# Projection units, turned outputs and gates re-ordered in an eight-core hybrid decoder trunk, with four first PSUM banks and a chunk-paired first block

## The chip, the cores and the metric

The kernel runs on the eight cores of one Trainium2 chip. Each core computes one sequence of the batch of eight; the cores exchange nothing. The time is that of the slowest core, in microseconds (us). A core has five engines with instruction queues of their own: TensorE (PE; its weight loads are listed as PEld), VectorE (DVE), ScalarE (ACT), GpSimd (POOL) and SyncE (SP). Each works its queue in the order of the program, and they wait for each other by semaphores that the kernel names itself.

## What is computed

Two layers, each a token mixer and then a gated feed-forward with a causal convolution of width 3; RMS norms ahead of each, residual adds behind. The first mixer is a gMLP, the second block-sparse attention (MoBA). Cut to what the change touches:

```python
D_MODEL, SEQ, N_HEADS, MOBA_BLOCK, MOBA_TOPK = 1024, 2048, 8, 256, 3

def gmlp_mixer(h, w_in, v_gain, w_s, b_s, w_out):
    z = jax.nn.gelu(h @ w_in)                      # [u | v], 2048 columns each
    u, v = jnp.split(z, 2, axis=-1)
    v = rms_norm(v, v_gain)
    ...                                            # masked 128x128 mixing per chunk and group
    return (u * s) @ w_out

def moba_mixer(h, w_qkv, w_o):
    q, k, v = ...                                  # q and k with rotary positions
    k_mean = jnp.mean(kb, axis=3)                  # mean key of each block of 256
    gate = jnp.einsum('bhsd,bhnd->bhsn', q, k_mean)
    gate = jnp.where(past, gate, NEG_INF)
    _, sel = lax.top_k(gate, 3)                    # three past blocks per query
    # softmax over the selected blocks and the (causal) own block, times v
    return out @ w_o
```

## The kernel before

All activations stay in SBUF, turned (`hT`, `yT`: 128 features by tokens). Weights come in slabs through four slots (`wslot`), loaded by POOL in a fixed order; a slab is loaded once the slab that had the slot four earlier is used up (`load_through`).

**Start.** The first half's input comes in four pieces of 256 columns ("0a", "0b", "1a", "1b"). ScalarE squares a piece, TensorE sums the squares over features with a matrix of ones (`pe_stat_first`), ScalarE makes the inverse root, VectorE the eight normalized rows (`dve_y`, L1218). `pe_v` then makes the gMLP's values: for each of eight 128-token chunks 8 matmuls of 512 columns (L627), one after each row. Chunk by chunk, with the statistics (L583) put in between.

**Head 0's projections.** The attention's first head is projected ahead of everything else: 12 units (`UNITS_FIRST`), each 512 tokens of query, key or value, in two PSUM banks (pb6, pb7) in turn. A unit is done in two chunks (`pe_chunk`: L839 query and key, L834 value). A query or key unit is rotated: ScalarE swaps its halves into `r2` (L1098, L1099), POOL multiplies by the sine (L1533), VectorE multiplies the bank by the cosine into `r1` (L1367), POOL adds both into `qT` or `kT` (L1536). `r1` and `r2` have two buffers. The bank is free once `r1` is made (`pe_take`). VectorE also sums keys per block (`dve_key_sums`), and makes the last tile's rows (`dve_y(e, 1, 3, ...)`) in two parts between the units. Then come the gate matmul (L848) and the scores.

**Heads.** A head has 20 steps (t, n): for each query tile t of 512, key blocks n = 0 to 2t + 1. In each step TensorE issues the scores of two steps ahead (L905, into two bank pairs), one chunk of the next head's units (two where n = 0), the step's extras, and the weighted values (L929, banks pb4 and pb5). Extras: `out` turns a finished query tile by four transposes (L867), which ScalarE copies to `attnT` (L1119); `gate` scores the next head's queries against mean keys; VectorE ranks the result (L1388 to L1399, `dve_gates`); `flip` turns the resulting mask (L858), VectorE copies it to `mrow` (L1405), and SP writes it to memory and loads it back, repeated over partitions, as `mrep2`, `mrep2d`, `mrep3`, `mrep3d` (L1573 to L1582). VectorE applies these masks from step 6 on (L1425), and the own-block mask on the diagonal (L1414), one step ahead of TensorE (`dve_masks`). When a query tile ends, VectorE divides by the sums (`dve_normalize`, L1438, L1440); the next tile's weighted values wait for that.

Units, gate, flip, out and the output projection take pb6 and pb7; `bank_users` assigns them in the order of the program, and each user waits for the one that had the bank before it. A head's twelve units thus run within the head before; POOL's loads of the slabs two heads on stand behind the last rotated unit (`Wqk`) and, since they wait for the last unit, at the next head's top (`Wvh`).

Of the kernel before, what the change touches and what calls it, by code (L numbers as in the profile page):

```python
# [135 lines left out]
UNITS = [("k", 0), ("k", 1), ("k", 2), ("k", 3), ("q", 2), ("q", 3), ("q", 0), ("q", 1), ("v", 0), ("v", 1), ("v", 2), ("v", 3)]  # L136
UNITS_FIRST = [("k", 0), ("v", 0), ("k", 1), ("v", 1), ("k", 2), ("v", 2), ("q", 0), ("q", 1), ("q", 2), ("k", 3), ("q", 3), ("v", 3)]
# [10 lines left out]
def rotated(h):  # L148
    return [u for u in range(12) if units(h)[u][0] != "v"]

# [33 lines left out]
def extras_in(h, i):  # L184
# [4 lines left out]
    if i == (1 if h == 7 else 0) and h not in (0, 4):  # L189
        x.append(("out", h - 1, 3))  # L190
    if i == 3:
        x.append(("out", h, 0))
    if i == 8:
        x.append(("out", h, 1))
    if i == (13 if h == 7 else 15):
        x.append(("out", h, 2))
    if h < 7 and i == 13:
        x.append(("gate", h + 1))
    if h < 7 and i == 17:
# [20 lines left out]
def bank_users():  # L220
# [9 lines left out]
    for user in order:  # L230
        b = user[2] % 2 if user[0] == "unit" else 1 - b
# [50 lines left out]
def build_nc():  # L282
# [124 lines left out]
    a_bank = single[2:4]  # L407
# [160 lines left out]
    def bank_of(*user):  # L568
        return a_bank[BANK[user]]
# [33 lines left out]

    def pe_v(e, half):
        for vb in range(4):
# [4 lines left out]
            for ch in CHUNKS:  # L610
                t0 = half * 1024 + ch * 128
                starts = {0: "0a", 2: "0b", 4: "1a", 6: "1b"} if half == 0 else {0: 2, 4: 3}
                fresh = starts.get(ch) if vb == 0 else None
                early = {0: "0a", 1: "0b", 3: "1a", 5: "1b"}
                if half == 0 and vb == 0 and ch in early:
                    pe_stat_first(e, early[ch], pb[FIRST_BANK[early[ch]]])
# [175 lines left out]
    def pe_take(e, *user):  # L792

        before = BEFORE[user]
        if before is None:
            e.wait_ge(dn_add.sem, dn_add.at[0, 1, 6 + BANK[user], 3])
# [99 lines left out]
    def pe_score(e, h, i):  # L896
        t, n = STEPS[i]
        c0, s, g = first_col(t, n), h % 2, h * NS + i
        if i == 0:
            e.wait_ge(rope_ok.sem, rope_ok.at[h, rotated(h)[-1]])  # L900
# [32 lines left out]
    def pe_attn(e):  # L933
# [7 lines left out]
        for h in HEADS:  # L941
            for i in range(NS):
# [3 lines left out]
                for c in chunks_in(h, i):  # L946
                    pe_chunk(e, h + 1, c)
                for extra in extras_in(h, i):
                    pe_extra(e, *extra)
                pe_pv(e, h, i)  # L950
# [9 lines left out]
    def act_square(e, g, p, i):  # L960
# [10 lines left out]
        if g == 3:  # L971
            if i == 0 and p == 0:
                e.wait_ge(unit_mm.sem, unit_mm.at[7, 11])
                e.wait_ge(rope_ok.sem, rope_ok.at[7, 7])
# [401 lines left out]

    def dve_unit(e, h, u):
        if u in rotated(h):
            dve_rope(e, h, u)
        for tt in TILES:  # L1380
# [79 lines left out]
    def dve_attn(e):  # L1460
        for u in range(12):
            dve_unit(e, 0, u)
            if u == 0:
                dve_y(e, 1, 3, 0, 4)
            if u == 2:
                dve_y(e, 1, 3, 4, 8)
        dve_gates(e, 0)
        dve_masks(e, 0, 0)
        for h in HEADS:
            for i in range(NS):  # L1470
# [4 lines left out]
                if after:  # L1475
                    dve_masks(e, *after)
# [234 lines left out]
```

## Time and profile before

| | |
|---|---|
| the two runs | 1767.4 and 1811.71 us, median 1789.56 |
| profiled execution | 1767.09 us, span of its slowest core 1765.5 us |
| spans of the cores in it | 1761.1 to 1765.5 us |
| PE busy | 1662.0 us, 94% of the span |
| DVE, ACT, POOL busy | 1305.8, 1008.2, 253.6 us |
| chain that ended last | PE 84%, DVE 5%, issue 5%, ACT 4% |

A row of the profile's groups names line, engine, operation, result and operands without buffer numbers. An idle time stands with what ended it: "<-ACT attnT L1119" is ScalarE's write of `attnT` at line 1119. A matmul's end is modelled: 512 columns are shown as 0.38 us, though the next one starts 0.22 us later. Every idle time behind such a matmul is therefore shown some 0.16 us short.

### The profile page before, as it was taken

To read this page: it belongs to the slowest core of one execution; us is meant where nothing else is said; L and a number is where in the kernel's file an instruction comes from. 1 tells how busy PE (TensorE), PEld (TensorE's weight loads), DVE (VectorE), ACT (ScalarE), POOL (GpSimd) and SP (SyncE) were. 2 spreads that over 40 slices of the span, in tenths; PEclk is the share of its full clock that TensorE was granted. 3 is DMA by queue.
4 is the path that set the end of the run, shared out by engine and by line. 5 is a ranking of instruction groups with operands and counts; after the bars stand their busy time and mean duration, and the time that the engine had idled before them with its cause. 6 is when DMAs were issued, how large, how long until landed. Compare 5 with 4: busy or idle time off the path is not lost.

```text
span 1765.5 us, 30258 instructions; the slowest of 8 cores (1761.1 to 1765.5 us)
## 1 busy us (share of the span) xinstructions
PE 1662.0 (94%) x9471; PEld 831.1 (47%) x9650; DVE 1305.8 (74%) x2151; ACT 1008.2 (57%) x1615; POOL 253.6 (14%) x281
## 2 busy tenths in 40 slices
PE   6999999999999999999788889888899999999997
PEld 2454444444444444444355553555444444444445
DVE  4485557659996599977566666666689992599967
ACT  4441243239981188843477762776669870388832
POOL 0000000000001100000544541444000000100000
PEclk9999999999999999999899999999999999999999
DMA  6753443432212532221122233233122213522114
GB/s 146 182 102 65 68 86 68 71 59 46 37 25 48 109 58 37 36 62 25 19 57 53 49 51 57 40 56 57 18 37 41 40 26 45 89 37 37 26 48 144
DMA packets 46523, 104.01 MB, mean 59 GB/s; under 512 B 3424, under 2 KB 21856, under 8 KB 45984
## 3 DMA queue, kind: packets, MB, share of 16 engines
q0 software_dynamic: 20736, 68.17, 23.9%
q1 hardware_dynamic: 25632, 33.90, 7.1%
q8 instruction: 82, 1.34, 0.3%
q14 instruction: 73, 0.60, 0.1%
HBM read 159.59 MB, written 10.62 MB: 96 GB/s over the span
## 4 chain that ended last, share of the span: by engine, by line
PE 84%; DVE 5%; issue 5%; ACT 4%; DMA 1%; POOL 0%; DVEq 0%; ACTq 0%; SPq 0%; POOLq 0%
PE pb L715 17%; PE pair L715 17%; PE pair L641 6%; PE pb L839 4%; PE pb L736 4%; PE pair L736 4%; PE pair L784 4%; PE pb L784 4%; PE pb L627 3%; PE pb L880 3%; PE pair L627 3%; PE pb L693 3%; PE pair L693 3%; PE pb L929 2%; PE pair L905 2%
## 5 line engine op out<-in xcount | busy, mean ns | idle before, releaser
L715 PE MATMUL pair<-yT,wslot 128*128 128x512 bf16 x1380 | 309.6, 379 | 1.5
L715 PE MATMUL pb<-yT,wslot 128*128 128x512 bf16 x1380 | 309.4, 379 | 1.6
L1304 DVE SCALAR_TENSOR_TENSOR tu<-au,cst,tu 128x512 f32<-128x512 f32 x352 | 262.8, 747 | 15.3 <-ACT tu L1068 4.9
L1304 DVE SCALAR_TENSOR_TENSOR tg<-ag,cst,tg 128x512 f32<-128x512 f32 x352 | 262.2, 745 | 5.7 <-ACT tg L1068 5.3
L1509 POOL DMA_DIRECT2D wslot<-wts x134 | 73.3, 548 | 1273.8 <-PE pb L715 542.2
L715 PEld LDWEIGHTS pb<-yT,wslot 128*128 128x128 bf16 x1408 | 137.7, 98 | 166.5 <-issue 0.6
L715 PEld LDWEIGHTS pair<-yT,wslot 128*128 128x128 bf16 x1408 | 137.7, 98 | 166.1 <-issue 0.2
L1113 ACT ACTIVATE pT<-pair 128x1024 bf16<-128x1024 f32 (+1 forms) x160 | 149.8, 938 | 98.7 <-PE pair L905 96.7
L839 PE MATMUL pb<-yT,wslot 128*128 128x512 bf16 x496 | 127.0, 387 | 27.7 <-ACT attnT L1119 19.6
L641 PE MATMUL pair<-yT,wslot 128*128 128x512 bf16 x496 | 118.2, 379 | 2.0 <-ACT uT L1033 1.2
L1348 DVE TENSOR_TENSOR actT<-tg,tu 128x512 bf16<-128x512 f32 x176 | 120.0, 684 | 0.0
L1090 ACT ACTIVATE tg<-tg 128x512 f32<-128x512 f32 x176 | 111.5, 634 | 6.5 <-DVE tg L1304 4.7
L929 PE MATMUL pb<-vh,pT 128*128 128x129 bf16 x1088 | 91.1, 221 | 14.7 <-DVE an L1440 9.2
L1063 ACT ACTIVATE ag<-pair 128x512 f32<-128x512 f32 x88 | 52.6, 598 | 89.3 <-PE pair L715 89.1
L986 ACT ACTIVATE sq_mid<-hT 128x512 bf16<-128x512 f32 (+1 forms) x72 | 41.8, 582 | 101.1 <-DVE hT L1328 100.1
L1533 POOL TENSOR_TENSOR r<-r,sinT 128x512 f32<-128x512 f32 x64 | 84.9, 1326 | 101.4 <-ACT r L1099 101.3
L1367 DVE TENSOR_TENSOR r<-pb,cosT 128x512 f32<-128x512 f32 x64 | 44.1, 689 | 73.4 <-ACT r L1099 71.8
L839 PEld LDWEIGHTS pb<-yT,wslot 128*128 128x128 bf16 x512 | 49.0, 99 | 91.7 <-issue 40.6
L929 PEld LDWEIGHTS pb<-vh,pT 128*128 128x128 bf16 x1088 | 71.7, 98 | 39.8 <-issue 22.3
L905 PE MATMUL pair<-qT,kT 128*128 128x512 bf16 (+1 forms) x284 | 81.2, 358 | 2.8 <-ACT pT L1113 0.9
L784 PE MATMUL pair<-actT,more 128*128 128x512 bf16 (+1 forms) x391 | 77.8, 355 | 0.2
L736 PE MATMUL pb<-actT,wslot 128*128 128x512 bf16 x346 | 77.0, 379 | 0.3
(155 smaller groups left out, 2582.3 us busy)
## 6 DMA issues: line engine op xcount, KB each, us to landing
wslot<-wts POOLq DMA_DIRECT2D x104, 512.0 KB, 5.5
wslot<-wts POOLq DMA_DIRECT2D x22, 352.0 KB, 4.6
mrep<-maskrows SPq DMA_DIRECT2D x8, 768.0 KB, 12.6
outT<-hT SPq DMA_DIRECT2D x6, 1024.0 KB, 4.2
hT<-xT SPq DMA_DIRECT2D x4, 1024.0 KB, 18.5
hT<-xT SPq DMA_DIRECT2D x2, 2048.0 KB, 20.8
mrep<-maskrows SPq DMA_DIRECT2D x8, 512.0 KB, 6.3
more<-wts POOLq DMA_DIRECT2D x10, 352.0 KB, 10.9
```

The costliest lines, as they stand in the source:

```text
L627: mm = e.matmul(pb[ch], lhsT=yT[:, k, t0:t0 + 128], rhs=wv[k // 4][:, k % 4, :], start=k == 0, stop=k == 7)
L641: mm = e.matmul(pb[i % 4][:, :], lhsT=wu[:, k, fc % 2, :], rhs=yT[:, k, ts(half * 2 + tt)], start=k == 0, stop=k == 7)
L715: mm = e.matmul(pb[bank], lhsT=wu[:, k, b, :], rhs=yT[:, k, ts(tt)], start=k == 0, stop=k == 7)
L736: mm = e.matmul(pb[m % 8], lhsT=wd[:, k, :], rhs=actT[:, k, ts(tt)], start=k == 0, stop=k == 10)
L784: mm = e.matmul(pb[dc][:, 0:width(p)], lhsT=wd[:, k, :], rhs=actT[:, k, cols(p)], start=k == 0, stop=k == 10)
L839: mm = e.matmul(bank[:, :], lhsT=wqk[:, k, "qk".index(kind), :], rhs=yT[:, k, ts(tt)], start=k == 0, stop=k == 7)
L905: mm = e.matmul(pair[g % 2][:, j, c0:512], lhsT=kT[s][:, kt * 128:(kt + 1) * 128], rhs=qT[s][:, t * 512 + c0:(t + 1) * 512], start=True, s ...
L929: mm = e.matmul(o_bank[x][:, qi * O_STEP:qi * O_STEP + 129], lhsT=p[:, j, ql * 128:(ql + 1) * 128], rhs=vh[s][:, kt, 0:129], start=kt == 0 ...
L1090: e.activation(out=tg[:, i, :], in_=tg[:, i, :], func=AF.Gelu_apprx_tanh).then_inc(gate_gelu.sem, 1)
L1113: e.activation(out=pT[g % 3][:, :, c0:512], in_=pair[g % 2][:, :, c0:512], func=AF.Exp, scale=scale).then_inc(p_exp.sem, 1)
L1304: e.scalar_tensor_tensor(out=t[:, i, :], in0=a[:, lo:lo + 512], scalar=cw(l, chunk, k), in1=t[:, i, :], op0=ALU.mult, op1=ALU.add).then_in ...
L1348: e.tensor_tensor(out=actT[:, n // 4, ts(n % 4)], in0=tg[:, i, :], in1=tu[:, i, :], op=ALU.mult).then_inc(act_ok.sem, 1)
```

## The change

- `pe_v_first` replaces the first block's order: two chunks (one piece) at once, feature row by feature row, and the next piece's statistic in the middle of a pair. POOL's load of the second slab pair waits for the piece "1b" instead of "1a".
- Head 0's units have four banks (pb6, pb7 and the two of the second score pair), another order, and from the seventh on VectorE makes the final sum of a rotated unit (`dve_rope_sum`) instead of POOL, behind the next unit's cosine product. The last tile's rows are made at once behind the first unit. The second score waits for the last two units, whose banks lie beside it.
- In the other heads query and value units alternate behind the keys.
- `out`, `gate` and `flip` stand one step later in heads 0 to 6, and behind the step's weighted values instead of ahead of them.
- Scores wait, at each tile's first step, for that tile's query and key instead of all at the head's first.
- Key sums of heads 1 to 7 move behind the next step's masks.

```diff
-UNITS = [("k", 0), ("k", 1), ("k", 2), ("k", 3), ("q", 2), ("q", 3), ("q", 0), ("q", 1), ("v", 0), ("v", 1), ("v", 2), ("v", 3)]
-UNITS_FIRST = [("k", 0), ("v", 0), ("k", 1), ("v", 1), ("k", 2), ("v", 2), ("q", 0), ("q", 1), ("q", 2), ("k", 3), ("q", 3), ("v", 3)]
+UNITS = [("k", 0), ("k", 1), ("k", 2), ("k", 3), ("q", 2), ("v", 0), ("q", 3), ("v", 1), ("q", 0), ("v", 2), ("q", 1), ("v", 3)]
+UNITS_FIRST = [("k", 0), ("v", 0), ("k", 1), ("v", 1), ("k", 2), ("v", 2), ("q", 2), ("k", 3), ("q", 3), ("q", 0), ("q", 1), ("v", 3)]
...
+def summed_by_vector(h, u):
+
+    return h == 0 and u >= 6
...
-    if i == (1 if h == 7 else 0) and h not in (0, 4):
+    if i == 1 and h not in (0, 4):
         x.append(("out", h - 1, 3))
-    if i == 3:
+    if i == (3 if h == 7 else 4):
         x.append(("out", h, 0))
-    if i == 8:
+    if i == (8 if h == 7 else 9):
         x.append(("out", h, 1))
-    if i == (13 if h == 7 else 15):
+    if i == (13 if h == 7 else 16):
         x.append(("out", h, 2))
-    if h < 7 and i == 13:
+    if h < 7 and i == 14:
         x.append(("gate", h + 1))
-    if h < 7 and i == 17:
+    if h < 7 and i == 18:
         x.append(("flip", h + 1))
...
-        b = user[2] % 2 if user[0] == "unit" else 1 - b
+        if user[:2] == ("unit", 0):
+            b = user[2] % 4
+        else:
+            b = user[2] % 2 if user[0] == "unit" else 1 - b % 2
...
+    def pe_v_first(e):
+
+        pe_stat_first(e, "0a", pb[FIRST_BANK["0a"]])
+        for n, p in enumerate(FIRST):
+            for k in CHUNKS:
+                wt, landed, value = slab("Wv0_%d" % (k // 4), 0)
+                wv = wt[:, :].rearrange("p (k c) -> p k c", k=4)
+                if n == 0 and k % 4 == 0:
+                    e.wait_ge(landed, value)
+                e.wait_ge(*y_done(0, p, k))
+                for ch in (2 * n, 2 * n + 1):
+                    mm = e.matmul(pb[ch], lhsT=yT[:, k, ch * 128:ch * 128 + 128], rhs=wv[:, k % 4, :], start=k == 0, stop=k == 7)
+                    if k == 7:
+                        mm.then_inc(v_mm.sem, 1)
+                if k == 3 and n < 3:
+                    pe_stat_first(e, FIRST[n + 1], pb[FIRST_BANK[FIRST[n + 1]]])
...
-        if i == 0:
-            e.wait_ge(rope_ok.sem, rope_ok.at[h, rotated(h)[-1]])
+        if n == 0:
+            e.wait_ge(rope_ok.sem, rope_ok.at[h, max(place(h, "q", t), place(h, "k", t))])
+        if g == 1:
+            for u in (10, 11):
+                e.wait_ge(*((vh_ok.sem, vh_ok.at[0, u]) if u in valued(0) else (r1_ok.sem, r1_ok.at[0, u])))
...
+                if h < 7:
+                    pe_pv(e, h, i)
                 for extra in extras_in(h, i):
                     pe_extra(e, *extra)
-                pe_pv(e, h, i)
+                if h == 7:
+                    pe_pv(e, h, i)
...
+    def dve_rope_sum(e, h, u):
+        kind, tt = units(h)[u]
+        k = h * 8 + rotated(h).index(u)
+        e.wait_ge(r2_ok.sem, r2_ok.at[h, u])
+        e.wait_ge(r1_ok.sem, r1_ok.at[h, u])
+        e.tensor_tensor(out=(qT if kind == "q" else kT)[h % 2][:, ts(tt)], in0=r1[:, k % 2, :], in1=r2[:, k % 2, :],
+                        op=ALU.add).then_inc(rope_ok.sem, 1)
+
     def dve_unit(e, h, u):
+        if h == 0 and u > 0 and u - 1 in rotated(h) and summed_by_vector(h, u - 1) and u not in rotated(h):
+            dve_rope_sum(e, h, u - 1)
         if u in rotated(h):
             dve_rope(e, h, u)
+            if h == 0 and u - 1 in rotated(h) and summed_by_vector(h, u - 1):
+                dve_rope_sum(e, h, u - 1)
+        if h == 0:
+            dve_key_sums_of(e, h, u)
...
             if u == 0:
-                dve_y(e, 1, 3, 0, 4)
-            if u == 2:
-                dve_y(e, 1, 3, 4, 8)
+                dve_y(e, 1, 3)
...
+                for c in chunks_in(h, i - 1) if i > 0 else []:
+                    if c % 2 == 1:
+                        dve_key_sums_of(e, h + 1, c // 2)
...
-        e.wait_ge(x_in["1a"].sem, x_in["1a"].last)
+        e.wait_ge(x_in["1b"].sem, x_in["1b"].last)
...
+                if summed_by_vector(h, u):
+                    continue
```

How the instructions stand, at three places. First TensorE at head 0's units; `pair1` holds the two extra banks, L839 and L834 (before), L862 and L857 (after) are the units. Before:

```order
L834 MATMUL pb7<-wslot2_54,yT_44 128x128 x32
L839 MATMUL pb6<-yT_44,wslot1_53 128x512 x8
L834 MATMUL pb7<-wslot2_54,yT_44 128x128 x32
L839 MATMUL pb6<-yT_44,wslot1_53 128x512 x8
L839 MATMUL pb7<-yT_44,wslot1_53 128x512 x8
```

And of the change:

```order
L857 MATMUL pb7<-wslot2_54,yT_44 128x128 x32
L862 MATMUL pair1<-yT_44,wslot1_53 128x512 x8
L857 MATMUL pair1<-wslot2_54,yT_44 128x128 x32
L862 MATMUL pb6<-yT_44,wslot1_53 128x512 x8
L857 MATMUL pb7<-wslot2_54,yT_44 128x128 x32
```

A unit now meets its bank again after three others instead of after one.

Second VectorE beside it, from the first unit's cosine product (`r_100`) on; L1218 and L1247 make the last tile's rows, L1411 is the new sum. Before:

```order
L1367 TENSOR_TENSOR r_100<-pb,cosT 128x512
L1218 SCALAR_TENSOR_TENSOR yT<-hT,cst,rs_mid_64 128x512 x4
L1367 TENSOR_TENSOR r_100<-pb,cosT 128x512
L1371 TENSOR_REDUCE km_104<-kT_93 128x2
L1218 SCALAR_TENSOR_TENSOR yT<-hT,cst,rs_mid_64 128x512 x4
```

And of the change:

```order
L1396 TENSOR_TENSOR r_100<-pb,cosT 128x512
L1247 SCALAR_TENSOR_TENSOR yT<-hT,cst,rs_mid_64 128x512 x8
L1396 TENSOR_TENSOR r_100<-pair,cosT 128x512
L1400 TENSOR_REDUCE km_104<-kT_93 128x2
L1396 TENSOR_TENSOR r_100<-pb,cosT 128x512
L1400 TENSOR_REDUCE km_104<-kT_93 128x2
L1396 TENSOR_TENSOR r_100<-pair,cosT 128x512
L1400 TENSOR_REDUCE km_104<-kT_93 128x2
L1396 TENSOR_TENSOR r_100<-pair,cosT 128x512
L1411 TENSOR_TENSOR qT_91<-r_100,r_122 128x512
```

All eight rows now stand ahead of the second product, and a sum stands behind the product of the next rotated unit.

Third TensorE in steps 3 to 5 of a head (L905 and L931 scores, L839 and L862 units, L867 and L890 the turned output, L929 and L955 weighted values). Before:

```order
L839 MATMUL pb6<-yT_44,wslot3_55 128x512 x4
L867 MATMUL pb7<-ident_46,an_124 128x128 x4
L929 MATMUL pb4<-vh0_95,pT0_97 128x129 x4
L929 MATMUL pb5<-vh0_95,pT0_97 128x129 x4
L905 MATMUL pair0<-qT0_91,kT0_93 128x512 x2
L839 MATMUL pb7<-yT_44,wslot3_55 128x512 x4
```

And of the change:

```order
L862 MATMUL pb7<-yT_44,wslot3_55 128x512 x4
L955 MATMUL pb4<-vh0_95,pT1_98 128x129 x3
L955 MATMUL pb5<-vh0_95,pT1_98 128x129 x4
L890 MATMUL pb6<-ident_46,an_124 128x128 x4
L931 MATMUL pair1<-qT0_91,kT0_93 128x512 x2
L862 MATMUL pb7<-yT_44,wslot3_55 128x512 x4
```

Before, the unit behind the turn takes the turn's bank, pb7; in the change it goes on in pb7 while the turn has pb6.

## Rows read from the trace of the kernel before

**Rows 1.** Head of the profile's page: span and instructions.

```profile
span 1765.5 us, 30258 instructions; the slowest of 8 cores (1761.1 to 1765.5 us)
```

**Rows 2.** TensorE's waits: total us, times, longest us.

```profile
PE pb L839 <- ACT attnT L1119: 19.6, 19, 1.6
...
PE pb L929 <- DVE an L1440: 9.2, 9, 1.2
```

**Rows 3.** Timeline, start: start us, length us, engine, line, operation [idle before].

```profile
22.37 5.76 PE L627 MATMUL pair<-wslot,yT 128*128 128x512 bf16 x16
...
30.81 3.15 PE L627 MATMUL pb<-wslot,yT 128*128 128x512 bf16 x8
...
33.80 1.24 PE L583 MATMUL pb<-sq,ones 128*128 128x256 bf16 x8
...
36.22 3.25 DVE L1218 SCALAR_TENSOR_TENSOR yT<-hT,cst,rs_tail 128x256 bf16<-128x256 f32 x8 [2.78 <-ACT rs_tail L994]
...
41.56 7.07 PE L627 MATMUL pair<-wslot,yT 128*128 128x512 bf16 x31
```

**Rows 4.** Timeline of head 0's projections, all engines.

```profile
838.25 1.89 PE L839 MATMUL pb<-yT,wslot 128*128 128x512 bf16 x8
...
844.09 4.19 DVE L1218 SCALAR_TENSOR_TENSOR yT<-hT,cst,rs_mid 128x512 bf16<-128x512 f32 x4
...
857.62 0.59 ACT L1098 ACTIVATE r<-pb 64x512 f32<-64x512 f32 x1 [4.22 <-PE pb L839]
...
872.49 0.34 PE L848 MATMUL pb<-kmb,qT 128*128 128x8 bf16 x8 [3.29 <-POOL qT L1536]
```

**Rows 5.** Stretch behind the gate: engines' busy us (instructions), then granted clock.

```profile
872.00:880.00 8.00, 6.56 (x31) 2.72 (x33) 2.69 (x7) 3.39 (x5) 1.42 (x3) 0.57 0.69 98
```

**Rows 6.** Timeline of TensorE, head 1 and the next head's mark.

```profile
924.62 0.39 PE L867 MATMUL pb<-ident,an 128*128 128x128 bf16 x4
...
930.09 0.62 PE L929 MATMUL pb<-vh,pT 128*128 128x129 bf16 x8
...
940.39 0.39 PE L929 MATMUL pb<-vh,pT 128*128 128x129 bf16 x4 [1.20 <-DVE an L1440]
...
946.14 1.02 PE L839 MATMUL pb<-yT,wslot 128*128 128x512 bf16 x4 [1.41 <-ACT attnT L1119]
...
969.63 0.39 PE L867 MATMUL pb<-ident,an 128*128 128x128 bf16 x4
```

**Rows 7.** Timeline of POOL, then VectorE, in head 1.

```profile
939.74 1.26 POOL L1536 TENSOR_TENSOR kT<-r,r 128x512 bf16<-128x512 f32 x1
940.96 1.72 POOL L1533 TENSOR_TENSOR r<-r,sinT 128x512 f32<-128x512 f32 x1
...
940.16 1.39 DVE L1425 TENSOR_TENSOR pT<-pT,mrep 128x1024 bf16<-128x1024 bf16 x1
941.47 0.68 DVE L1367 TENSOR_TENSOR r<-pb,cosT 128x512 f32<-128x512 f32 x1
...
955.89 0.21 DVE L1388 TENSOR_TENSOR gm<-pb,negb 128x64 f32<-128x64 f32 x1
...
959.00 1.89 DVE L1425 TENSOR_TENSOR pT<-pT,mrep 128x1024 bf16<-128x1024 bf16 x3
```

**Rows 8.** Timeline: head 1's first mask, a weight load, next masks' write and load.

```profile
936.21 0.73 DVE L1425 TENSOR_TENSOR pT<-pT,mrep 128x1024 bf16<-128x1024 bf16 x1
...
957.06 0.59 POOL L1509 DMA_DIRECT2D wslot<-wts  x1
...
964.82 0.28 SPq L1573 DMA_DIRECT2D maskrows<-mrow  x1
...
966.80 0.50 SPq L1578 DMA_DIRECT2D mrep2d<-maskrows  x1
```

**Rows 9.** The line of the second mask load, L1578: its eight loads.

```profile
DMA to landing us min/median/max: 7.8/8.6/10.6
```

**Rows 10.** DMA issues from 956 to 958: KB, us to landing.

```profile
wslot<-wts POOLq DMA_DIRECT2D x1, 512.0 KB, 6.0
```

## What was predicted

> **What bounds the kernel now.** First the head of the page: the slowest core's span is 1765.5 us [rows 1], and the profiled execution took 1767.09 us, 1.6 more than the span. The two runs shown are 1767.4 and 1811.71 (median 1789.56); the sum is made against 1767.09, 22.5 under that median and level with the lower run, and the forecast is for an execution like it. TensorE is the bound, so only time in which it waits can be won. Second, TensorE's view of waits [rows 2]: the two largest groups inside the attention are unit matmuls that wait for ScalarE's copy of turned outputs (19.6 us, 19 times) and weighted values that wait for VectorE's normalized outputs (9.2, 9 times). Third, the timelines at the three places that the diff touches: the first value block [rows 3], head 0's projections [rows 4, 5], and one of the heads 1 to 6 [rows 6, 7]. Last, the mask loads [rows 8 to 10], because the change moves the instruction that feeds them. The feed-forward parts and the gMLP past its first block are not touched.
>
> **Start (first value block).** Matmuls at full clock stand 0.216 us apart: 32 of them (one record missing) in 7.07 less the 0.38 of the last one's tail [rows 3]. Where they follow VectorE's normalized rows, they stand (3.15 - 0.38) / 7 = 0.395 apart, because one row serves one matmul [rows 3]. After the change one row serves two (both chunks of a piece), 0.432 us of work, so TensorE sets the pace. Up to the third statistic nothing changes: 16 matmuls behind the second one, as now (22.37, 5.76 us [rows 3]), then the third until 29.0. After that: 8 matmuls to 30.7, 8 of the next pair to 32.5, the fourth statistic to 33.5 (now 33.80 + 1.24 = 35.04 [rows 3]), 8 to 35.2. Rows begin 36.22 - 35.04 = 1.2 behind the statistic [rows 3], so the first is there by 35.1, and the last 16 matmuls take 3.5: 38.65, against 41.56 [rows 3] now. **-2.9**, between 0 (another wait takes it) and -4.3 (three paced groups of 8 x 0.179). The later POOL load of the second slab pair has 8 us of room and costs nothing.
>
> **Head 0's projections.** Now the first gate matmul starts at 872.49, behind a wait of 3.29 us [rows 4]. With four banks the first six units run without a wait: three key units of 8 x 0.216, three value units of 32 x 0.057 and a statistic, 11.3 us from 838.25 [rows 4] to 849.6. The seventh then needs the second key's cosine product. VectorE now makes all eight rows of the last tile before it: the first four take 4.19 us as now [rows 4], the others, with POOL mostly idle, about 3.7, which puts that product at 852.0 to 852.7. TensorE idles 3.1 us there. From there a chain sets the end. VectorE's final sums stand behind the next unit's product, and ScalarE's next swap but one waits for them. What does a sum cost beside POOL? The nearest row from one side is the cosine product, which reads one operand from PSUM: 0.68 inside a POOL instruction, undisturbed. From the other side, a mask with both operands in SBUF: 1.39 where three in a row take 1.89, ending 0.55 behind POOL's instruction [rows 7]. The sum has both operands in SBUF, so I take the second: it waits POOL's 1.26 out [rows 7]. The Trainium skill, page "SBUF — State Buffer", section "Who interferes with whom", says that a VectorE instruction with two SBUF inputs and a GpSimd one that reads SBUF block each other, whoever starts first holding the port pair; by it the sum is blocked too, and without it the projections would end 2.6 us earlier. Per unit: two swap copies 1.2 (0.59 each [rows 4]), product by POOL 1.26, sum 0.6, and hand-overs 0.2: 3.3 us, against two POOL instructions, 2.7 with their gaps, now. The sums of the last four needed units end near 860.2, 863.4, 866.7 and 869.9; the scores of the first tile need the fourth, where they now come behind 872.49 + 0.4. That is -3.0. The second score's new wait, for the last value's copy, ends before that and costs nothing. The granted clock, 0.57 in the stretch behind the gate [rows 5], is full or half there, and the new 3.1 us idle may bring a further half-clock stretch; I take **-2.5**, between +1 (half clock doubles the next two units' 1.7 us each) and -8 (TensorE's own 21 us of matmuls alone).
>
> **Heads 0 to 6.** One head is 969.63 - 924.62 = 45.0 us [rows 6]. Its matmuls, counted at 0.216 for 512 columns, half that for 256 and (0.62 - 0.39) / 4 = 0.057 for 128 or 129 (8 and 4 in a row [rows 6]), are 7.8 (scores) + 13.9 (query and key units) + 7.2 (values) + 7.75 (weighted values) + 1.5 (turns, gates) = 38.2; so 6.8 us are waits, some 3 of them of the turned-output kind (1.41 at step 9 [rows 6]). Now a turn stands ahead of the weighted values in a step that ends a unit; the next unit takes the turn's bank at once. After, it stands in a step that begins a unit, in the other bank, which nobody needs for a step: those waits go. The scores' waits per tile cost nothing while the last query (unit 10, step 17) is summed before its scores are issued at the next head's step 0, some 4 us later; beyond that each us is TensorE's. What is then late, step by step with the same durations: out 3 waits 0.55 for the bank's last cosine product (the unit ended 1.8 us ago; matmul tail, two swap copies, product and hand-overs are 2.35), out 0 0.15, gate 0.15, flip 0.25; the wait of step 6 for normalized outputs falls from 1.20 [rows 6] to about 0.7, since the key sum (0.61) no longer stands ahead; 0.1 at step 12. The gate comes half a step later, and VectorE's rank chain (955.89 to 959.00 [rows 7]) then meets POOL twice: the masks of step 16 come 1.7 late (0.45 now; bounds 0.4 and 1.8). Sum 3.6.
>
> One more thing moves: the flip of the masks goes from step 17 to 18, so SP's mask write and four loads start 2.3 us later against the next head, which itself reaches step 6 0.7 earlier. Now SP's write stands 4.8 us ahead of the next head's mark (964.82 against 969.63), the second load is issued 2.0 behind it and lands 7.8 to 10.6 later [rows 6, 8, 9], so 5 to 7.8 behind the mark; the first mask that needs it stands 11.6 behind (936.21 against 924.62 [rows 6, 8]). That room of 4 to 6.6 us shrinks by 3.0, to 1 to 3.6. And POOL's weight loads for two heads on, issued now at 957.06 [rows 8], well ahead, and behind the mask loads, come together just ahead of them, since the last rotated unit is now the eleventh: 512 KB, 6.0 us alone [rows 10]. Between no delay and all of it plus the second slab's 2.5, I take 2.5 us later landing: 1.0 us of wait per head (0 to 5) as a mean over heads 1, 2, 3, 5 and 6, and 2.5 (0 to 7) in head 7, whose steps are shorter. Head 4 has the output projection ahead of it.
>
> Sum per head: 6.8 - 3.6 - 1.0 = 2.25, five times 11.3; head 0 2.0 and head 4 2.5 (no out 3); head 7 costs 2.5. **-13.3**. New order of values and queries: TensorE's work is the same; ScalarE's 1.2 us swaps leave steps 8 to 12, where they stood ahead of the 1.41 wait [rows 6]. In steps 0 to 5 ScalarE has 12.0 us of work against TensorE's 12.1, so nothing more can be won there.
>
> Total -2.9 - 2.5 - 13.3 = -18.7: **1748**.
>
> **Rivals.** (a) The masks land in time all the same: 7.5 us more are won, 1740. For it: two earlier weight loads queued behind the mask loads rather than among them. (b) Slower than before: POOL's two slabs go first through the DMA queues and the mask loads behind them; each head then waits 5 us at step 6, head 7 7, that is 20 + 4.5 more than forecast: 1773. It decides from 4.4 us of late landing per head (26.2 won without masks, over six heads). Against it: sharing was what the second slab did. (c) Nearly all waits go: sums beside POOL at 0.68, no late masks, rank chain in time: 45 in the heads and 5 elsewhere, 1717. Against it: the mask stretched to 1.39 [rows 7]. (d) The change does nothing for head 0's projections: the 3.1 us idle drops the clock and the chain starts later: +2.5 instead of -2.5, 1753.
>
> **How the numbers follow.** Forecast 0.37, (a) 0.27, (d) 0.20, (b) 0.08, (c) 0.08. The range leaves out (c) and the end of (b): 1731 to 1773. Over 2% (about what a measurement of this kernel can tell from no change) is below 1731.7 or above 1802: faster 0.08, same 0.91, slower 0.01; no case, not even (b), reaches the last by itself.
>
> **What would show it.** Right: the second value block starts near 38.7; first scores near 870; no wait of unit matmuls for the turned copy in heads 0 to 6; head pitch 42 to 43 us; at step 16 a wait of 1 to 2 us for masks; VectorE waiting for the second mask load at step 6. Wrong: final sums of 0.7 us inside POOL's instructions, a pitch above 44 or under 40, or mask waits over 3 us.

## The result, and the profile after

The changed kernel takes 1759.36 us (median) against 1769.64 for the kernel before, measured side by side: ratio 0.9947, 95% interval 0.9933 to 0.9961, some 9.4 us less. (Medians here are over all executions; the ratios leave out those in which one half of the chip ran at a lower clock throughout.) The forecast was 1748 us, 18.7 less than the profiled execution of before. The sign was right and the time lies in the range, but the gain is half of what was forecast.

The head of the changed kernel's page, beside [rows 1]:

```profile
span 1757.4 us, 30464 instructions; the slowest of 8 cores (1743.5 to 1757.4 us)
```

The spread is the first surprise: the cores of the kernel before lie within 4.4 us of each other [rows 1], those of the changed one within 13.9. The time is that of the slowest core. So the stages are best read twice, as a mean over the eight cores of the profiled execution and on its slowest core. In the table "projections" run from the first unit matmul to ScalarE's second exponential of head 0, a head from that exponential to the same one of the next head, and head 7 to the last matmul of the output projection; us, worked out from the traces. A head's "pitch" is this length of one head.

| | before, mean | changed, mean | difference | before, core 2 | changed, core 5 | difference | forecast |
|---|---|---|---|---|---|---|---|
| up to the first unit matmul | 839.0 | 835.7 | -3.3 | 838.3 | 837.4 | -0.9 | -2.9 |
| projections of head 0 | 35.1 | 34.6 | -0.5 | 36.0 | 36.2 | +0.2 | -2.5 |
| heads 0 to 6 | 351.3 | 339.2 | -12.1 | 351.7 | 340.7 | -11.0 | -15.8 |
| head 7 | 67.3 | 70.2 | +2.9 | 68.4 | 72.1 | +3.7 | +2.5 |
| the rest | 471.1 | 470.9 | -0.2 | 471.2 | 470.9 | -0.3 | 0 |
| span | 1763.7 | 1750.6 | -13.1 | 1765.5 | 1757.4 | -8.1 | -18.7 |

**Start.** The timeline of TensorE on the slowest core, answering to [rows 3]: start us, length us, operation.

```profile
24.53 5.47 PE L623 MATMUL pair<-wslot,yT 128*128 128x512 bf16 x16
...
34.41 1.04 PE L591 MATMUL pb<-sq,ones 128*128 128x256 bf16 x8
35.28 5.59 PE L623 MATMUL pb<-wslot,yT 128*128 128x512 bf16 x24
40.71 7.07 PE L650 MATMUL pair<-wslot,yT 128*128 128x512 bf16 x32
```

The last 24 matmuls behind the fourth statistic run without a wait, some 0.23 us apart where TensorE's own pace is 0.216 (L623 is the first value block, L650 the second). On this core the first 16 start 2.2 us later than on the core of before (24.53 against 22.37 [rows 3]), so the second block starts at 40.71; counted from them it is 3.0 us sooner, and over all cores the stage gives 3.3.

**Head 0's projections**, answering to [rows 4]:

```profile
851.85 6.51 PE L862 MATMUL pair<-yT,wslot 128*128 128x512 bf16 x16 [3.18 <-DVE r L1396]
858.20 3.62 PE L862 MATMUL pb<-yT,wslot 128*128 128x512 bf16 x16
...
869.32 0.36 PE L871 MATMUL pb<-kmb,qT 128*128 128x8 bf16 x8 [3.99 <-DVE kmb L1404]
871.60 1.44 PE L931 MATMUL pair<-qT,kT 128*128 128x512 bf16 x4 [1.92 <-DVE qT L1411]
```

The seventh unit waits 3.18 us for VectorE's cosine product, as forecast (3.1). But the 16 matmuls of this unit and the next take 6.51 us and the 16 behind them only 3.62: the first ones run at half clock (granted clock 0.52 from 852 to 858 on this core, 1.00 from 858 to 864). Cores without such a stretch in head 0's projections are called undisturbed below.

**Heads.** TensorE's waits in head 1 (engine, tile and line, releaser, total us, times, longest us): first of before (core 2, 921.7 to 966.7), then of the changed kernel (core 3, 915.3 to 958.3).

```profile
PE pb L839 <- ACT attnT L1119: 3.1, 3, 1.4
PE pb L929 <- DVE an L1440: 1.2, 1, 1.2
PE pb L929 <- DVE pT L1425: 0.7, 2, 0.5
PE pb L867 <- DVE r L1367: 0.3, 1, 0.3
```

```profile
PE pb L955 <- DVE pT L1470: 1.1, 1, 1.1
PE pb L890 <- DVE r L1396: 0.9, 2, 0.6
PE pb L955 <- DVE an L1485: 0.6, 1, 0.6
PE pb L871 <- DVE r L1396: 0.5, 1, 0.5
PE pb L881 <- DVE r L1396: 0.3, 1, 0.3
```

The unit matmuls' waits for turned outputs (attnT) are gone, and smaller ones stand in their place: weighted values for masks (pT), turned outputs, gate and flip for the bank's last cosine product (r). The sum is 5.2 before and 3.5 after (5.3 and 3.4 if the rounded rows are added). The pitch of head 1 is 43.0 (core 5: 925.01 to 968.04, where [rows 6] have 45.0).

**Late masks.** On the slowest core, around the start of head 3: POOL's weight loads, SP's mask write and loads, and VectorE's first use.

```profile
1005.90 1.25 POOL L1555 DMA_DIRECT2D wslot<-wts  x2
```

```profile
1005.78 0.28 SPq L1623 DMA_DIRECT2D maskrows<-mrow  x1
1007.44 0.37 SPq L1627 DMA_DIRECT2D mrep<-maskrows  x1
1007.86 1.69 SPq L1628 DMA_DIRECT2D mrep2d<-maskrows  x1
```

```profile
1022.44 0.69 DVE L1470 TENSOR_TENSOR pT<-pT,mrep 128x1024 bf16<-128x1024 bf16 x1 [2.69 <-DMA mrep2d<-maskrows]
```

```profile
DMA to landing us min/median/max: 4.6/9.3/14.4
```

Both weight loads, of 512 KB each here, are issued 0.1 and 0.8 us behind the mask write and ahead of all mask loads. The last row is of the second mask load over the eight heads: up to 14.4 us to landing where [rows 9] have at most 10.6. VectorE waits 2.69 us for it. Head 3 took 46.7 us on this core, and 43.0 on cores 2 and 4. Only about half of that is the wait itself (TensorE stands 1.82 us for the mask): behind it the granted clock is 0.75 from 1022 to 1028, and 16 value matmuls take 1.91 us where the same 16 take 1.06 further on. Head 7 had a mask wait on every core, of 1.4 to 3.4 us. The late masks make most of the spread; the half-clock stretches in head 0's projections add to it.

### The profile page after: what moved, and what is told of

Same layout as the page of the kernel before. It is cut to its first block, busy times and chain, and to the rows that moved or that the text cites. A ratio compares the mean times of both kernels' runs of the same rounds, so it can differ in the third digit from the quotient of the medians.

```text
span 1757.4 us, 30464 instructions; the slowest of 8 cores (1743.5 to 1757.4 us)
## 1 busy us (share of the span) xinstructions
PE 1670.1 (95%) x9650; PEld 835.0 (48%) x9650; DVE 1302.6 (74%) x2156; ACT 1006.2 (57%) x1615; POOL 249.1 (14%) x276
## 4 chain that ended last, share of the span: by engine, by line
PE 84%; ACT 5%; DVE 4%; issue 4%; DMA 2%; DVEq 0%; ACTq 0%; POOL 0%; SPq 0%; POOLq 0%
PE pb L738 17%; PE pair L738 17%; PE pair L664 6%; PE pb L759 4%; PE pair L759 4%; PE pair L807 4%; PE pb L807 4%; PE pb L716 3%; PE pb L862 3%; PE pb L903 3%; PE pair L716 3%; PE pb L650 3%; PE pair L650 3%; PE pair L931 2%; PE pb L955 2%
## 5 line engine op out<-in xcount | busy, mean ns | idle before, releaser
L738 PE MATMUL pb<-yT,wslot 128*128 128x512 bf16 x1408 | 311.2, 379 | 0.1
L738 PEld LDWEIGHTS pb<-yT,wslot 128*128 128x128 bf16 x1408 | 137.7, 98 | 166.4 <-issue 0.5
L862 PE MATMUL pb<-yT,wslot 128*128 128x512 bf16 x480 | 120.6, 383 | 1.4 <-DVE mrow L1450 1.4
L955 PE MATMUL pb<-vh,pT 128*128 128x129 bf16 x1088 | 92.2, 222 | 15.5 <-DVE pT L1470 9.9
L955 PEld LDWEIGHTS pb<-vh,pT 128*128 128x128 bf16 x1088 | 73.7, 99 | 47.1 <-issue 26.3
L931 PE MATMUL pair<-qT,kT 128*128 128x512 bf16 (+1 forms) x320 | 89.7, 363 | 2.9 <-DVE qT L1411 1.9
L903 PE MATMUL pb<-attnT,wslot 128*128 128x512 bf16 x256 | 65.7, 397 | 15.2 <-DVE hT L1492 5.4
```

Of the source, the lines that this page charges most:

```text
L738: mm = e.matmul(pb[bank], lhsT=wu[:, k, b, :], rhs=yT[:, k, ts(tt)], start=k == 0, stop=k == 7)
L862: mm = e.matmul(bank[:, :], lhsT=wqk[:, k, "qk".index(kind), :], rhs=yT[:, k, ts(tt)], start=k == 0, stop=k == 7)
L903: mm = e.matmul(bank_of("wo", hg, tt, dc)[:, :], lhsT=wo[:, k, :], rhs=attnT[:, k, ts(tt)], start=k == 0, stop=k == 3)
L931: mm = e.matmul(pair[g % 2][:, j, c0:512], lhsT=kT[s][:, kt * 128:(kt + 1) * 128], rhs=qT[s][:, t * 512 + c0:(t + 1) * 512], start=True, s ...
L955: mm = e.matmul(o_bank[x][:, qi * O_STEP:qi * O_STEP + 129], lhsT=p[:, j, ql * 128:(ql + 1) * 128], rhs=vh[s][:, kt, 0:129], start=kt == 0 ...
```

## Experiments

All ratios are to the kernel before, measured side by side; times per stage are means over the eight cores unless said otherwise.

**Weight loads behind the masks (e1).** POOL's loop over heads; the loads around head 4's masks stay where the changed kernel has them:

```diff
         for h in HEADS:
-            load_through(("Wqk%d" % h, 0))
+            if h in (0, 5):
+                load_through(("Wqk%d" % h, 0))
             for n, u in enumerate(rotated(h)):
+                if h not in (0, 5) and n == 3:
+                    load_through(("Wvh%d" % (h - 1), 0))
+                    load_through(("Wqk%d" % h, 0))
...
-            load_through(("Wvh%d" % h, 0))
+            if h == 4:
+                load_through(("Wvh4", 0))
+        e.wait_ge(mask_in3.sem, mask_in3.at[7])
+        load_through(("Wvh7", 0))
```

> The changed kernel with one thing moved: POOL issues the two 512 KB weight loads for two heads on behind the third summed product of the next head (for the last head: behind the landing of its masks) and no longer 0.1 and 0.8 us behind SP's mask write. Theory A (the mask loads queue behind these two loads): the second mask load lands 4 to 7 us behind the write, as in head 0 where no weight load is near (4.3 to 4.6), instead of 8.3 to 14.4; VectorE waits for masks in no head; head 3 comes to 43.3 us on every core (now up to 46.8), head 7 to 42.5 (now 43.8 to 47.6); the cores lie within 6 us of each other (now 14) and the slowest is about 8 us shorter than in the changed kernel, 1751. Theory B (the masks are late because the flip stands one step later): landing gets at most 2 us shorter, head 3 and head 7 keep most of their waits, 1757 to 1759. Theory C (the cores differ for another cause, such as the half-clock stretch of head 0's projections): the spread stays over 10 us, gain under 3.

1750.36 us, ratio 0.9895 (0.9881 to 0.9908). The same place on its slowest core, loads of POOL and then of SP, and the landing of the second mask load over the heads:

```profile
1016.08 1.12 POOL L1555 DMA_DIRECT2D wslot<-wts  x2
```

```profile
1002.23 0.28 SPq L1630 DMA_DIRECT2D maskrows<-mrow  x1
...
1004.30 0.50 SPq L1635 DMA_DIRECT2D mrep2d<-maskrows  x1
```

```profile
DMA to landing us min/median/max: 6.4/7.7/10.7
```

Theory A holds in its effect: but for 0.3 us on core 3 in head 7 no core waits for masks, head 3 is 43.0 to 43.3 on all cores, head 7 67.8 (70.2 in the changed kernel), the spread is 4.6 and the slowest core 8.8 shorter. The landing fell less than A said: as a mean over cores the second mask load lands 6.0 to 7.5 us behind its issue, by head, where heads 1 to 7 of the changed kernel have 7.4 to 13.5. Head 4 is the check within this run: its two weight loads still go out ahead of the mask loads (1045.60, with the write at 1045.48, on core 7), and it is the slowest there on every core, 8.9 to 10.7 and 10.0 as a mean. The 10.7 in the row above is head 4's. B falls, since the flip's step is unchanged and the waits are gone; C falls with the spread.

**Flip back in step 17 (e2).**

```diff
-    if h < 7 and i == 18:
+    if h < 7 and i == 17:
         x.append(("flip", h + 1))
```

> The changed kernel with the flip of the rank rows back in step 17; all else as in the changed kernel. Theory A (queueing behind the weight loads): SP's write stands 2.3 us earlier, so the mask loads are issued about 0.6 us ahead of the weight loads and share with them: they land 8 to 10 us behind a write that has 16 us of room, and no head waits for masks; but the flip then stands right ahead of the last unit in the same bank, which waits 0.5 to 1.0 us for its copy in each of seven heads: 1755. Theory B (the flip's step alone): the same landing, no late masks, 1751 and no new wait.

1771.14, ratio 1.0006 (0.9997 to 1.0015): both theories missed. Late masks were left on few cores (head 7 on three, head 3 on one), so the earlier write may help them, though each head also grew by 1.6 us or more (pitch 44.6 at least, heads 0 and 4 by 3), which gives the loads more room. TensorE's wait in head 1 on core 3:

```profile
PE pb L881 <- DVE r L1396: 2.0, 1, 2.0
```

Not the unit behind the flip waits but the flip itself: its bank was last held by the query unit that ended in that same step, and it waits for that unit's cosine product.

**Old order of units (e3).**

```diff
-UNITS = [("k", 0), ("k", 1), ("k", 2), ("k", 3), ("q", 2), ("v", 0), ("q", 3), ("v", 1), ("q", 0), ("v", 2), ("q", 1), ("v", 3)]
+UNITS = [("k", 0), ("k", 1), ("k", 2), ("k", 3), ("q", 2), ("q", 3), ("q", 0), ("q", 1), ("v", 0), ("v", 1), ("v", 2), ("v", 3)]
```

> The changed kernel with the order of units of heads 1 to 7 as before (all keys, all queries, then the four values); extras stay behind the weighted values and in their new steps. My theory: the turned outputs' place is what takes the waits away, the order of units does nothing for TensorE, and the eighth unit being the last rotated one sends the first weight load out in mid head again: pitch of heads 1, 2, 5, 6 43.0 to 43.5, no wait for masks, cores within 6 us, 1752. Rival (the order of queries and values in turn is needed, since ScalarE's swap copies stand ahead of the turned copies in steps 8 to 12): unit matmuls wait for turned copies again, pitch 44 to 45, 1760 to 1767.

1748.94, ratio 0.9879 (0.9864 to 0.9894). Better than my theory: heads 1, 2, 5, 6 take 42.2 to 42.5 where the changed kernel has 43.0 to 43.4. Waits of head 1 (core 5, 912.9 to 955.1):

```profile
PE pb L890 <- DVE r L1396: 1.3, 3, 0.7
PE pb L955 <- DVE pT L1470: 0.7, 2, 0.5
PE pb L955 <- DVE an L1485: 0.6, 1, 0.6
```

No wait for attnT returns, so queries and values in turn are not needed for that gain. They cost 0.8 us per head: with values last, gate and flip follow value units in their bank instead of queries, and their waits for a cosine product (0.5 and 0.3) are gone. And with the eighth unit the last rotated one, the first weight load leaves in mid head, so that late masks remain in head 7 alone, on four cores.

**Turned outputs ahead of the weighted values again (e8)**, in their new steps:

```diff
-                if h < 7:
-                    pe_pv(e, h, i)
                 for extra in extras_in(h, i):
                     pe_extra(e, *extra)
-                if h == 7:
-                    pe_pv(e, h, i)
+                pe_pv(e, h, i)
```

> The changed kernel with turned outputs and gates ahead of the weighted values of their step again, in their new steps and banks. Theory A (the place against the weighted values matters): TensorE reaches each of them 0.3 to 0.9 us sooner, so their waits for VectorE's cosine products grow by about that, five times a head: pitch of heads 1, 2, 5, 6 44 to 45 against 43.0, time 1766 to 1772. Rival (only the step, and with it the bank, matters): pitch 43.0 to 43.3, time within 2 us of the changed kernel's 1759.

1762.96, ratio 0.9963 (0.995 to 0.9976). Pitch 43.6 to 43.7 without late masks, some 0.65 above the changed kernel: between the two theories. The time says less here, because the late masks grew as well: VectorE's wait in head 7 is 3.4 to 5.9 us, and head 7, whose order this run does not touch, takes 74.1 us as a mean against 70.2. Waits of head 1 (core 6):

```profile
PE pb L890 <- DVE r L1393: 1.5, 2, 0.8
PE pb L871 <- DVE r L1393: 1.0, 1, 1.0
PE pb L881 <- DVE r L1393: 0.7, 1, 0.7
```

Each is 0.3 to 0.6 longer than in the changed kernel, as A says. But the waits for attnT stay away with the turn ahead of the weighted values, so it is the step, and with it the bank, that removes those.

**Start alone (e4)** and **start and head 0 without the heads (e12).** e4 is the kernel before with `pe_v_first` and POOL's wait for piece "1b"; e12 is the changed kernel with `UNITS`, `extras_in` and the place of the extras as before.

> The kernel before with one part of the change: the first value block with two chunks for each normalized row (and POOL's second slab pair behind the last input piece). My step: 2.9 us less at the first unit matmul, as a mean over cores (839.1 before; 836.2 then), all of it kept to the end, since what follows is bound by TensorE: ratio 0.998 to 0.9987. Rival: the start's gain is lost again in the wait for the next slabs or inputs: first unit matmul at 839, ratio 1.000.

> The changed kernel with its part on heads undone: order of units, steps of turned outputs, gates and flips, and their place ahead of the weighted values as before; the start and head 0's projections stay changed. From the traces: first unit matmul 2.9 to 3.3 us sooner, first scores 31.6 behind it on undisturbed cores against 32.6 before, so that part is worth 1.0 there and not the 2.5 that I took from one core whose projections stood behind a half-clock stretch (34.7); pitch of heads 1 and 2 45.0 as before, no late masks. In all 4 us less than before, 1765. If the 2.5 holds, 5.5 less.

e4: 1763.95, ratio 0.9983 (0.9974 to 0.9993), first unit matmul at 835.5: 3.5 us sooner, and kept (3.0 us by the ratio). e12: 1757.94, ratio 0.9947 (0.9933 to 0.996): the same as the whole change. First scores stood at 31.6 or 32.0 on five cores, so on undisturbed cores that part is worth 1.0. But the pitch of heads 1 and 2 is not the 45.0 that I expected, it is 44.3. Waits of head 1 (core 3):

```profile
PE pb L862 <- ACT attnT L1145: 3.1, 3, 1.4
PE pb L955 <- DVE an L1482: 0.6, 1, 0.6
PE pb L955 <- DVE pT L1467: 0.4, 1, 0.4
```

The wait for normalized outputs (an) has halved, with the turned outputs where they were.

**Key sums one step later (e13)**, in the kernel before:

```diff
                 if after:
                     dve_masks(e, *after)
+                for c in chunks_in(h, i - 1) if i > 0 else []:
+                    if c % 2 == 1:
+                        dve_key_sums_of(e, h + 1, c // 2)
                 for c in chunks_in(h, i):
                     if c % 2 == 1:
                         dve_unit(e, h + 1, c // 2)
```

> The kernel before with one small part of the change: in heads 1 to 7 VectorE's key sums stand one step later, behind the next step's masks. In e12 (heads otherwise as before) the pitch of heads 1 and 2 is 44.3 instead of 45.0, and TensorE's wait for normalized outputs 0.6 instead of 1.2. Theory: the key sums' place alone does that: pitch 44.3, wait 0.6, six heads by 0.7 and so some 4 to 5 us less than before, ratio 0.9972 to 0.9978. Rival: the scores' waits for each tile's own rotated rows do it: pitch 45.0, ratio 1.000.

1764.27, ratio 0.9973 (0.9962 to 0.9984), pitch 44.3. Over the whole kernel on core 3, where [rows 2] have 9.2 us in 9 waits:

```profile
PE pb L929 <- DVE an L1444: 5.0, 9, 0.6
```

So the theory holds, and these few lines alone give half of what the whole change gives. In head 3, e12 gains 1.3 us more than this run (44.3 against 45.6); why is not shown.

**Both repairs (e9), and three variants of head 0 on top.** e9 is e1 with e3's order of units.

> The changed kernel with e1's later weight loads and e3's old order of units together. If the two costs are separate (late masks, and the query units ahead of gate and flip): pitch of heads 1 to 6 as in e3 (42.1 to 42.5), no wait for masks in head 7, which comes to 66 to 67 us on every core (e3: 66.0 to 71.3), cores within 5 us, 1742 to 1745. If e3's gain came from the mask loads alone, nothing is added to e1's 1750.

1743.94, ratio 0.986 (0.9845 to 0.9875): the two costs are separate. Heads as in e3, no late mask on any core, head 7 67.3, spread 5.1.

e5 lets POOL make head 0's sums:

```diff
 def summed_by_vector(h, u):
-    return h == 0 and u >= 6
+    return False
```

> e9 with POOL making all final sums of head 0 again, none on VectorE. In e1's trace a unit of the chain takes 3.27 us there (two swap copies, POOL's product, the sum of 1.18 beside it, and ScalarE's next swap behind the sum), where POOL's product and sum in a row take 2.8. Theory A (VectorE's sums lengthen the chain): the fourth needed sum comes 4 x 0.47 = 1.9 us sooner, and first scores stand 29.5 to 30.5 us behind the first unit matmul on undisturbed cores (31.6 in the changed kernel): about 1.5 us less than e9. Theory B (VectorE's sums relieve POOL, which is the bound of the chain): 33 to 34.5, 1.5 to 3 us more than e9.

1743.17, ratio 0.9856 (0.9841 to 0.9871). The chain with VectorE's sums, in e1 on core 3:

```profile
858.89 1.27 POOL L1583 TENSOR_TENSOR r<-r,sinT 128x512 f32<-128x512 f32 x1 [1.99 <-ACT r L1128]
...
860.81 0.59 ACT L1127 ACTIVATE r<-pb 64x512 f32<-64x512 f32 x1 [2.06 <-DVE kT L1411]
...
862.16 1.26 POOL L1583 TENSOR_TENSOR r<-r,sinT 128x512 f32<-128x512 f32 x1 [1.99 <-ACT r L1128]
862.19 0.69 DVE L1396 TENSOR_TENSOR r<-pb,cosT 128x512 f32<-128x512 f32 x1 [1.47 <-ACT r L1128]
862.80 1.17 DVE L1411 TENSOR_TENSOR qT<-r,r 128x512 bf16<-128x512 f32 x1
```

POOL's products stand 3.27 us apart, and the sum takes 1.17 and ends 0.55 behind POOL's instruction (862.16 + 1.26 = 863.42, and 863.97), as the mask of [rows 7] does: it waits that instruction out. TensorE in e5, core 1:

```profile
863.68 0.34 PE L871 MATMUL pb<-kmb,qT 128*128 128x8 bf16 x8 [2.79 <-DVE kmb L1404]
864.96 1.02 PE L931 MATMUL pair<-qT,kT 128*128 128x512 bf16 x4 [0.93 <-POOL qT L1590]
868.15 1.01 PE L931 MATMUL pair<-qT,kT 128*128 128x512 bf16 x2 [2.17 <-POOL qT L1590]
```

A is right for the first score (29.1 us behind the first unit matmul on undisturbed cores), but the third score then waits 2.17 us for the last query, and head 0 is 1.7 us longer. The 0.8 us between the medians of e9 and e5 is less than their intervals can tell.

e6 splits VectorE's rows of the last tile again (`dve_y(e, 1, 3, 0, 4)` behind the first unit, the other four behind the third).

> e9 with VectorE's eight normalized rows of the last tile split again, four behind the first unit and four behind the third, as before the change. The seventh unit waits 3.18 us for the second key's cosine product, which stands behind those eight rows (0.67 each). Theory A: that product comes 2.7 us sooner, but the four rows then stand ahead of the third key's product, so the chain behind it gains under 1 us: first scores 30.6 to 31.6 behind the first unit matmul on undisturbed cores, time 0 to 1 us less. Theory B: all 2.7 us reach the scores: 29.

1745.48, ratio 0.9869 (0.9854 to 0.9884): no gain, B falls and A is not reached. On core 7 the bank is free early now, and TensorE waits as long for the rows themselves:

```profile
850.94 3.35 PE L862 MATMUL pair<-yT,wslot 128*128 128x512 bf16 x8 [3.23 <-DVE yT L1247]
```

e10 fills TensorE's waits:

```diff
+        def fill(n):
+            for _ in range(n):
+                e.matmul(pb[5][:, 0:512], lhsT=yT[:, 0, 0:128], rhs=yT[:, 0, 0:512], start=True, stop=True)
         for c in range(24):
+            if c == 12:
+                fill(14)
             pe_chunk(e, 0, c)
...
+        fill(18)
         pe_gate(e, 0)
+        fill(8)
```

> e9 with matmuls that compute nothing used, in the waits of head 0's projections: 14 ahead of the seventh unit (14 x 0.216 = 3.0 us of a wait of 3.18), 18 ahead of the first gate (3.9 of 4.3), 8 ahead of the first score (1.7 of 1.94), into a bank that nobody holds then. Theory A (the idle time costs a half-clock stretch behind it, on some cores behind the seventh unit and on all behind the gate, where the granted clock was 0.51 to 0.6): first scores stand 31.6 behind the first unit matmul on all eight cores (now 31.6, 33.0 or 34.2 to 34.6), and the 6 us behind the first scores run at full clock, 1 to 3 us sooner: 2 to 5 us less than e9 on the slowest core. Theory B (the clock falls for another reason, or chains on the other engines set those times): within 1 us of e9.

1741.44, ratio 0.9864 (0.9835 to 0.9893). Core 4 in stretches of 6 us (busy us of TensorE, granted clock, DMA share, GB/s), first e9, then e10:

```profile
845.00:851.00 6.00, 2.44 (x32) 0.81 0.00 0
851.00:857.00 6.00, 6.00 (x19) 0.62 0.00 0
...
863.00:869.00 6.00, 0.51 (x11) 0.73 0.00 0
869.00:875.00 6.00, 4.36 (x11) 0.50 0.00 0
```

```profile
845.00:851.00 6.00, 5.79 (x50) 1.00 0.01 3
851.00:857.00 6.00, 6.00 (x29) 1.00 0.00 0
...
863.00:869.00 6.00, 4.90 (x29) 1.00 0.00 0
869.00:875.00 6.00, 3.72 (x27) 1.00 0.01 3
```

With the waits filled the clock stays at 1.00 and first scores stand 31.6 behind the first unit matmul on all eight cores (31.6 to 34.5 in e9); head 0 takes 42.9 instead of 44.8, and the cores lie within 2.0 us. A holds for the clock: these stretches at the 1.2 GHz level belong to the idle time ahead of them. Of the time, less is left: projections and head 0 get 1.4 and 1.9 us shorter as means over cores, but head 7 takes 68.5 us instead of 67.3, which this run does not explain. The mean core gains 1.7 and the slowest core of the profiled execution 3.5; by their ratios e10 and e9 cannot be told apart.

**Filler with POOL's sums (e11).**

> e10 with POOL making all final sums of head 0, and fewer filling matmuls where its waits are shorter (14 ahead of the seventh unit, 11 ahead of the gate, 3 ahead of the first score, 9 ahead of the third score, which in e5 waited 2.17 for the last query). From e5: first scores 29.1 behind the first unit matmul on all cores instead of 31.6, of which some 1.6 go again at the third score (head 0 took 46.6 instead of 45.0 there): with the clock held, head 0 takes 44.5 instead of 42.9, 0.5 to 1 us less than e10 in all: 1740. If the clock still falls in the last wait, no gain on e10.

Ratio 0.9855 (0.9838 to 0.9873): head 0 took 44.6 and first scores stood at 29.1, as expected, but the sum cannot be told from e10. By their ratios e5, e9, e10 and e11 (0.9855 to 0.9864) are one group: 24 to 26 us under the kernel before, and 15 to 16 under the changed one.

## Why the prediction was wrong by half

The time lies between rivals (d), 1753, and (b), 1773, and each came true in part: the clock drop of (d) on three of eight cores, the late masks of (b) mainly in two heads.

**Start, -2.9: right.** Mean over cores -3.3, alone -3.5 (e4).

**Head 0's projections, -2.5: the mechanism right, the size not.** The chain was as forecast: 3.1 us of wait ahead of the seventh unit (3.18), 3.3 per unit (3.27), the sum blocked beside POOL (1.17). The Trainium skill, page "SBUF — State Buffer", section "Who interferes with whom", says that a VectorE instruction with two SBUF inputs and a GpSimd one that reads SBUF block each other. The trace agrees: 1.17 for the sum against 0.69 for the product that reads PSUM, beside the same POOL instruction. First scores came 31.6 behind the first unit matmul where the working gives 31.65. But the -2.5 was taken against core 2 of before, whose projections stood behind a half-clock stretch (granted clock 0.72 from 854 to 860; first scores at 34.7). Undisturbed cores had 32.6, so it is worth 1.0; and on the slowest core of the changed kernel a half-clock stretch took that back (34.2). Rival (d) named this clock drop; e10 shows it. The bound of -8 does not follow from the 21 us named for it (838.25 + 21 is 13.6 ahead of 872.9).

**Heads, -13.3: the step that failed is "6.8 - 3.6", the waits before less the waits after.** The two numbers are in different measures. The 6.8 is what the pitch leaves beside 38.2 us of matmuls. The 3.6 is a list of waits as the profile shows them (it starts from the 1.20 of [rows 6] and the 0.45 at step 16). But a shown wait behind a matmul is some 0.16 us short, and short gaps are not listed. In the seven waits that the view gives as 5.2 us, TensorE's matmuls start 6.4 us later than at their own pace (before, core 2); in the six given as 3.5 it is 4.5 (changed kernel, core 3). In one measure the waits go from 5.2 to 3.5, or from 6.8 to 43.0 - 38.2 = 4.8. So a head without late masks gains 1.7 to 2.0, not 3.2; in e1, heads 1, 2, 5 and 6 gain 1.9 to 2.2. That is some 4.6 us over these four heads, and head 4 gave 1.0 and not 2.5: the largest part of the miss. Head 3 gave 3.4. That the list of 3.6 agrees with the shown 3.5 is luck in part: the mask wait of step 16 was 1.1 instead of 1.7, the gate's 0.5 instead of 0.15 and that of `out` 0 0.3 instead of 0.15.

**Late masks: right in cause, near in total, wrong in place.** POOL's two loads "just ahead of" the mask loads were named, with 2.5 us later landing; it is 2.3 (7.6 to 9.9, mean of heads 1 to 7 over all cores). They were priced at 1.0 per head and 2.5 in head 7, 7.5 in all. Between e1 and the changed kernel they cost 4.8 us as a mean over cores. On the slowest core they cost about 8 (head 3 46.7 against 43.1, head 7 72.1 against 67.8), half-clock stretches included. Nothing is lost in head 2, and in heads 1 and 5 only one or two cores wait. What I did not see is that cores are hit unequally and the time is that of the worst: the mean core gained 13.1, the slowest 8.1.

**"New order of values and queries: TensorE's work is the same", and nothing lost by it: wrong.** The order costs 0.8 per head and is what moves the weight loads ahead of the masks (e3). The part that I gave least space, the key sums' place (1.20 to "about 0.7" in one clause; 0.6 measured), gives 0.7 per head by itself (e13). The whole part on heads, which was to bring most, brings nothing more to the time than e12 has without it: turned outputs -2.1 per head, order of units +0.8, late masks up to 8 on one core.

## What to carry to other kernels

Take the waits before and the waits after in the same measure: both from the view of waits for one period of the loop, or both as what the pitch leaves beside the same matmuls. Subtracting one kind from the other counts as a gain what is only the difference of the measures. When a change moves the instruction after which a queue issues its loads, look at what else is then in flight, and price the delay on the worst core, since its time is the kernel's. A change of several parts should be taken apart: here one part in the middle of it gave half of the gain, and another took it away.

## What was not expected of the hardware

The same 3.2 us of idle TensorE was followed by a half-clock stretch on some cores and not on others: in the changed kernel three cores had first scores at 34.1 to 34.4 behind the first unit matmul, and five at 31.6 to 32.0. Filled with matmuls, all eight had 31.6. The landing of the same mask load varied on one core from 4.6 to 14.4 us. In e1 it was 6.4 to 8.5 on the slowest core in the seven heads with no weight load just ahead, and 10.7 in the one head with two.

Open: head 7 took 66.9 to 70.1 us with hardly any late mask (e1), by core, in steps near 1.6 us; the clock dips there too (from 1254 to 1266 the granted clock was 0.72 on core 7, which took 70.1, and 0.87 on core 0, which took 67.0), but no run here takes that apart. It also was not tried why head 3's mask loads are the slowest of all heads (13.5 us as a mean over cores). Both weight loads ahead of them are of 512 KB, where heads 1, 2, 4 and 5 have one of 512 and one of 256; but heads 6 and 7 have two of 512 as well, and their mask loads land in 9.5 and 9.7.
